# A fifth place for high parts during the attention of a two-layer decoder trunk

### Which function is being tuned?

```python
def diff_attention(xn, w_qkv, ..., w_o, lambda_init):
    q, k, v = jnp.split(xn @ w_qkv, 3, axis=-1)      # 8 heads; q and k in two halves of 64, v of 128
    ...
        s = jnp.einsum('bhcqd,bhckd->bhcqk', q_blk, k) * ATTN_SCALE
        a = jax.nn.softmax(jnp.where(causal, s, -jnp.inf), axis=-1)
        w = a[:, :, 0] - lam * a[:, :, 1]
        return jnp.einsum('bhqk,bhkv->bhqv', w, v)
    ...
    return (rmsnorm(o, sub_g) * (1.0 - lambda_init)).reshape(B, S, -1) @ w_o

def conv_glu_ffn(xn, w_up, conv_w, conv_b, w_down):
    u = causal_depthwise_conv3(xn @ w_up) + conv_b    # 1024 -> 2 * 2816
    gate, up = jnp.split(u, 2, axis=-1)
    return (jax.nn.silu(gate) * up) @ w_down          # 2816 -> 1024

def reference(x, p, ...):
    h = x
    for i in range(2):
        hn = rmsnorm(h, mix_norm_g[i])
        h = h + (diff_attention(hn, ...) if i == 0 else multiscale_pool(hn, ...))
        h = h + conv_glu_ffn(rmsnorm(h, ffn_norm_g[i]), w_up[i], ...)
        h = h + jax.nn.sigmoid(rmsnorm(h, ple_norm_g[i]) @ w_ple_gate[i]) * (p[i] @ w_ple_proj[i])
    return rmsnorm(h, final_norm_g)
```

### Which lines change?

There are five `w_hi` places from the start and two more after the attention, instead of four and two. The 8 KB in each partition come from the values (`v_hi`, `v_lo`), which now hold six heads: heads 6 and 7 are written over heads 0 and 1, which have been used by then. Behind the attention the 8 KB come from `gs`, the gated products of the feed-forward, which is now a ring of five blocks instead of 11 blocks. Splits look five units ahead in the feed-forward instead of four, and four instead of three in the loop over the heads. Elsewhere they look three ahead, as before. Two `up` units of layer 0 (the second half of steps 3 and 7) leave `NATIVE`, so they are split.

```diff
--- before.py
+++ after.py
@@ -51,8 +51,10 @@
 
 
 RAW = (9, 2, 1)
-HIGH = (4, 2, 0)
-AHEAD = 4
+HIGH = (5, 2, 0)
+AHEAD = 5
+G_HELD = 5
+V_HELD = 6 * V_DIM
 
 
 def plan():
@@ -86,7 +88,7 @@
 
 FIRST, N_UNITS = plan()
 
-NATIVE = {FIRST[f"up0.{i}"] + 1 for i in (3, 7)} | {FIRST[f"up1.{i}"] + 1 for i in range(1, BLOCKS) if i % 3}
+NATIVE = {FIRST[f"up1.{i}"] + 1 for i in range(1, BLOCKS) if i % 3}
 NATIVE |= {FIRST["wo"] + 2, FIRST["wo"] + 3, FIRST["pool"]} | {FIRST[f"up{layer}.0"] + half for layer in range(2) for half in range(2)}
 NATIVE |= {FIRST[f"down0.{BLOCKS - 2}"], FIRST[f"down0.{BLOCKS - 1}"], FIRST[f"down1.{BLOCKS - 2}"], FIRST[f"down1.{BLOCKS - 1}"]}
 NATIVE |= {FIRST["gate1"], FIRST["gate1"] + 1}
@@ -197,8 +199,8 @@
         stage = ExitStack()
         x_raw = sb("x_raw", [P, KT, SEQ], F32, stage)
         stage.close()
-        v_hi = sb("v_hi", [P, TT, D], F32R, attn)
-        v_lo = sb("v_lo", [P, TT, D], F32R, attn)
+        v_hi = sb("v_hi", [P, TT, V_HELD], F32R, attn)
+        v_lo = sb("v_lo", [P, TT, V_HELD], F32R, attn)
         inv_b = sb("inv_b", [P, SEQ], F32, attn)
         q_hi = sb("q_hi", [P, HEADS, T0], F32R, attn)
         q_lo = sb("q_lo", [P, HEADS, T0], F32R, attn)
@@ -217,7 +219,7 @@
 
         late = ExitStack()
         emb = [sb("emb0", [T0, D], F32, late), sb("emb1", [OWN, D], F32, late)]
-        gs = sb("gs", [P, 2 * BLOCKS, 2 * T0], F32R, late)
+        gs = sb("gs", [P, 2 * G_HELD, 2 * T0], F32R, late)
         u_sb = sb("u_sb", [T0, 2, 512], F32, late)
         conv = sb("conv", [P, 2, 4, T0], F32, late)
         silu = sb("silu", [P, 2, 2, T0], F32, late)
@@ -229,6 +231,7 @@
         h_shift = sb("h_shift", [T1, D], F32, late)
         h1 = sb("h1", [T1, D], F32, late)
         raw_and_low(range(RAW[0] + RAW[1], sum(RAW)), late)
+        w_hi += [sb(f"w_hi{HIGH[0] + HIGH[1] + s}", [P, UNIT], F32R, late) for s in range(HIGH[2])]
         late.close()
         h_own, half_sum, gate = h[0:OWN, :], emb[0][0:OWN, :], u_sb
 
@@ -313,6 +316,15 @@
 
             return gate[0:OWN, (0, 1, 1)[piece], (slice(0, 512), slice(0, 256), slice(256, 512))[piece]]
 
+        def down_unit(nb):
+
+            return FIRST[f"down{nb // BLOCKS}.{nb % BLOCKS}"]
+
+        def g_split(nb):
+
+            at = 2 * (nb % G_HELD)
+            return gs[:, at:at + 2, :]
+
         QUARTERS = [slice(k * 512, (k + 1) * 512) for k in range(4)]
 
         def quarter_of(unit, k):
@@ -342,6 +354,8 @@
         CONV_ROWS = (T0 - CONV + 1, OWN)
         CONV_AT = (CONV - 1, 0)
         V_COLUMNS = (slice(0, HALF), slice(HALF, HALF + 256), slice(HALF + 256, D))
+
+        V_PLACES = (slice(0, HALF), slice(HALF, HALF + 256), slice(0, 256))
 
         def value_out(part, t):
 
@@ -469,7 +483,7 @@
         def _(act):
             emitted = 2
 
-            def splits(n, ahead=HIGH[0] - 1):
+            def splits(n, ahead=3):
 
                 nonlocal emitted
                 while emitted <= min(n + ahead, N_UNITS - 1):
@@ -537,7 +551,7 @@
 
             def value_high(part, t):
                 act.wait_ge(v_mm, TT * part + t + 1)
-                act.activation(v_hi[:, t, V_COLUMNS[part]], value_out(part, t), ACT.Copy, scale=key_i[:, t:t + 1]).then_inc(vhi_done, 1)
+                act.activation(v_hi[:, t, V_PLACES[part]], value_out(part, t), ACT.Copy, scale=key_i[:, t:t + 1]).then_inc(vhi_done, 1)
 
             for part in range(2):
                 for t in range(TT):
@@ -588,7 +602,7 @@
                                    accum_out=sums[:, 2 * hd + c:2 * hd + c + 1]).then_inc(exp_done, 1)
 
             for i in range(HEADS):
-                splits(FIRST["k"] + i // 2)
+                splits(FIRST["k"] + i // 2, HIGH[0] - 1)
                 act.wait_ge(k32_done, i + 1)
                 if i >= 2:
                     act.wait_ge(s_mm, i - 1)
@@ -661,7 +675,9 @@
                         splits(here + 2, AHEAD)
                     if tiles and FIRST[f"down{layer}.{b}"] in SPLIT:
                         act.wait_ge(g32_done, nb + 1)
-                        act.activation(gs[:, 2 * b:2 * b + 2, at:at + rows_out], g32[:, b % 2, :, 0:rows_out], ACT.Copy).then_inc(ghi_done, 1)
+                        if nb >= G_HELD:
+                            act.wait_ge(unit_done, down_unit(nb - G_HELD) + 1)
+                        act.activation(g_split(nb)[:, :, at:at + rows_out], g32[:, b % 2, :, 0:rows_out], ACT.Copy).then_inc(ghi_done, 1)
                 if layer == 0:
                     splits(FIRST["gate0"] + 1, 0)
 
@@ -810,8 +826,8 @@
 
             def value_low(part, t):
                 dve.wait_ge(vhi_done, TT * part + t + 1)
-                dve.scalar_tensor_tensor(v_lo[:, t, V_COLUMNS[part]], value_out(part, t), key_i[:, t:t + 1],
-                                         v_hi[:, t, V_COLUMNS[part]].bitcast(F32), ALU.mult, ALU.subtract).then_inc(vlo_done, 1)
+                dve.scalar_tensor_tensor(v_lo[:, t, V_PLACES[part]], value_out(part, t), key_i[:, t:t + 1],
+                                         v_hi[:, t, V_PLACES[part]].bitcast(F32), ALU.mult, ALU.subtract).then_inc(vlo_done, 1)
 
             for part in range(2):
                 for t in range(TT):
@@ -964,8 +980,8 @@
                         splits(FIRST[f"down{layer}.{BLOCKS - 3}"], 0)
                     if tiles and FIRST[f"down{layer}.{b}"] in SPLIT:
                         dve.wait_ge(ghi_done, split_downs(nb))
-                        dve.tensor_tensor(gs[:, 2 * b:2 * b + 2, lo_at:lo_at + rows_out], g32[:, b % 2, :, 0:rows_out],
-                                          gs[:, 2 * b:2 * b + 2, at:at + rows_out].bitcast(F32), ALU.subtract).then_inc(glo_done, 1)
+                        dve.tensor_tensor(g_split(nb)[:, :, lo_at:lo_at + rows_out], g32[:, b % 2, :, 0:rows_out],
+                                          g_split(nb)[:, :, at:at + rows_out].bitcast(F32), ALU.subtract).then_inc(glo_done, 1)
                     if i < BLOCKS - 1:
                         splits(here + 2, AHEAD)
                     elif i == BLOCKS - 1 and layer == 0:
@@ -1247,7 +1263,7 @@
             def outputs(hd):
                 pe.wait_ge(wtlo_done, hd + 1)
                 dst = head_output(hd)
-                vc = slice(hd * V_DIM, (hd + 1) * V_DIM)
+                vc = slice(hd * V_DIM % V_HELD, hd * V_DIM % V_HELD + V_DIM)
                 for t in range(TT):
                     at = slice(t * T0, (t + 1) * T0)
                     pe.matmul(dst, wT_hi[:, hd % 2, at], v_hi[:, t, vc], start=t == 0, stop=False)
@@ -1379,7 +1395,7 @@
                                              start=False, stop=k == 2 * BLOCKS - 1)
                             continue
                         for j, (g_at, part) in enumerate(ways):
-                            last = pe.matmul(bank[4 + c][0:out_rows(m), :], gs[:, k, g_at],
+                            last = pe.matmul(bank[4 + c][0:out_rows(m), :], g_split(layer * BLOCKS + b)[:, kk, g_at],
                                              part(unit)[:, kk * D + c * HALF:kk * D + (c + 1) * HALF],
                                              start=k == 0 and j == 0, stop=False)
                     if c == 1:
```

### Where does the old version spend its time?

The page is one execution under the profiler, slowest core; times in us unless marked ns, Lnnn a source line. Parts: engine busy times, 40 slices in busy tenths (PEclk is TensorE's granted clock), DMA queues, the critical chain, the costliest instruction groups (busy, mean ns, idle before and its releaser), DMA issues.

```text
span 420.4 us, 5924 instructions; the slowest of 8 cores (417.6 to 420.4 us)
## 1 busy us (share of the span) xinstructions
PE 399.5 (95%) x1754; PEld 260.4 (62%) x1754; DVE 294.3 (70%) x485; ACT 255.2 (61%) x394; POOL 26.4 (6%) x48
## 2 busy tenths in 40 slices
PE   1999999999999999999999999999999999999991
PEld 1888868777779634656665665567446556565541
DVE  2474994577776564797896998574877679767465
ACT  4467872434556644687687867444577687754534
POOL 0065000000010002000000000200100000000000
PEclk9988998999999989988888889889988888888997
DMA  6999894320330899999999999996899999993001
GB/s 198 323 297 351 310 303 145 101 100 2 101 101 0 266 327 316 328 338 338 351 341 352 336 347 342 281 340 211 246 293 294 315 325 331 352 346 125 0 2 27
DMA packets 16376, 102.98 MB, mean 245 GB/s; under 512 B 2092, under 2 KB 2496, under 8 KB 4484
## 3 DMA queue, kind: packets, MB, share of 16 engines
q1 hardware_dynamic: 16024, 101.11, 73.2%
q0 software_dynamic: 240, 1.38, 1.2%
q10 hardware_dynamic: 80, 0.10, 0.1%
HBM read 102.06 MB, written 0.26 MB: 243 GB/s over the span
## 4 chain that ended last, share of the span: by engine, by line
PE 83%; DVE 6%; issue 4%; ACT 3%; DMA 1%; DVEq 0%; POOL 0%; SPq 0%; ACTq 0%; POOLq 0%
PE bank L1127 30%; PE bank L1124 15%; PE bank L1382 11%; PE bank L1378 4%; PE bank L1166 2%; PE bank L1168 2%; PE bank L1167 2%; PE bank L1184 2%; ACT e L586 2%; PE bank L1361 2%; PE bank L1186 2%; PE bank L1185 2%; PE bank L1281 1%; PE bank L1283 1%; PE bank L1282 1%
## 5 line engine op out<-in xcount | busy, mean ns | idle before, releaser
L751 DVE TENSOR_TENSOR w_lo<-w_raw,w_hi 128x2048 fp32r<-128x2048 f32 x69 | 156.7, 2286 | 16.5 <-ACT w_hi L483 16.5
L483 ACT ACTIVATE w_hi<-w_raw 128x2048 fp32r<-128x2048 f32 x69 | 131.6, 1908 | 4.9 <-DMA w_raw<-weights 3.0
L1127 PE MATMUL bank<-w_hi,xs 128*84 128x512 f32 (+1 forms) x328 | 120.4, 430 | 0.6 <-PE bank L1186 0.6
L1127 PEld LDWEIGHTS bank<-w_hi,xs 128*84 128x84 f32 (+1 forms) x328 | 53.0, 162 | 29.2 <-issue 2.0
L1127 PE MATMUL bank<-w_lo,xs 128*84 128x512 f32 (+1 forms) x164 | 69.2, 422 | 0.0
L1124 PE MATMUL bank<-w_raw,x 128*66 128x512 f32 (+2 forms) x136 | 67.4, 644 | 0.0
L1382 PE MATMUL bank<-w_hi,gs 128*84 128x512 f32 (+1 forms) x108 | 45.8, 465 | 0.0
L652 ACT ACTIVATE u_sb<-bank,small 84x512 f32<-84x512 f32 (+1 forms) x22 | 15.1, 685 | 46.1 <-PE bank L1124 28.9
L1124 PEld LDWEIGHTS bank<-w_raw,x 128*66 128x66 f32 (+2 forms) x136 | 20.4, 154 | 36.2 <-issue 34.2
L638 ACT ACTIVATE conv<-bank,cols 128x82 f32<-128x82 f32 (+1 forms) x88 | 29.0, 409 | 11.9 <-PE bank L1361 11.2
L1127 PEld LDWEIGHTS bank<-w_lo,xs 128*84 128x84 f32 (+1 forms) x164 | 26.5, 162 | 13.8 <-issue 1.2
(11 more groups left out here) (174 smaller groups left out, 563.9 us busy)
## 6 DMA issues: line engine op xcount, KB each, us to landing
w_raw<-weights SPq DMA_DIRECT2D x92, 1024.0 KB, 10.0
x_raw<-xT SPq DMA_DIRECT2D x8, 256.0 KB, 7.8
w_raw<-weights SPq DMA_DIRECT2D x4, 256.0 KB, 6.2
rows_sb<-rows POOLq DMA_DIRECT2D x1, 1008.0 KB, 13.3
h<-x_own SPq DMA_DIRECT2D x1, 336.0 KB
x<-xqT SPq DMA_DIRECT2D x1, 336.0 KB, 18.7
h<-h POOLq DMA_DIRECT2D x1, 256.0 KB, 5.8
cols<-columns SPq DMA_DIRECT2D x1, 176.0 KB, 18.4
```

The lines of the kernel that those rows point to most:

```text
L483: act.activation(high(m)[:, :], raw(m)[:, :], ACT.Copy).then_inc(hi_done, 1)
L751: dve.tensor_tensor(low(m)[:, :], raw(m)[:, :], high(m)[:, :].bitcast(F32), ALU.subtract).then_inc(lo_done, 1)
L1127: last = pe.matmul(dst, xs[:, k, x_at], part(unit)[:, kk * 512:(kk + 1) * 512], start=k == 0 and i == 0, stop=k == KT - 1 and i == len(way ...
```

### How fast was the old version?

| what | us |
|---|---|
| time before, median of 2 runs | 420.24 (419.67 to 420.81) |
| the profiled execution, its own time | 422.08 |
| its span, slowest core | 420.4 |
| busy: TensorE / VectorE / ScalarE | 399.5 / 294.3 / 255.2 |
| chain that ended last: TensorE / VectorE / ScalarE | 83% / 6% / 3% |

### What was expected?

The prediction took VectorE to bound the loop over the heads and TensorE the feed-forward of layer 0. It summed 420.2 + 2.2 - 0.2 - 2.1 = 420.1 us and said 420.0 us, between 417.6 and 422.6.

### What happened to the run time?

New time over old: 1.0088, so slower.

The changed kernel takes 424.86 us (median of 12 runs, 423.08 to 426.84) against 421.89 us for the kernel before (median of 11 runs): a ratio of 1.0088, 95% interval 1.0065 to 1.0111. It is slower: the medians lie 3.0 us apart, and the ratio, which is taken from means and leaves out the highest run of the kernel before (426.06 us), answers to 3.7 us. The prediction said 420.0 us, between 417.6 and 422.6.

What follows compares the result with a forecast made beforehand.

Steps and rivals of the forecast that it cites:

- The fourth split lengthens a turn of the loop: Loop over the heads, turn 2: a second split lengthens a turn already bound by VectorE by its full spacing, 2.2 us.
- The two halves cancel: Whole kernel: 2.2 us added in the loop against 0.2 us back behind it and 2.1 us back from two units.
- Two units give back 2.1 us: Feed-forward of layer 0: a native unit costs TensorE 4.20 us, a split one 3.15 us; two units save 2.1 us.
- A longer lead by itself gives nothing: Feed-forward of layer 0: looking further ahead gains nothing by itself, because TensorE waits for no split there.
- VectorE can follow, barely, with three splits in a step: Feed-forward of layer 0: three splits keep VectorE busy for 9.23 of a step's 9.80 us, so it keeps up.
- the slower outcome that the prediction named: Feed-forward: VectorE cannot hold 9.80 us for eight steps, TensorE waits about 0.4 us a step, ending at 423.3 us.
- 0.2 us given back behind the loop: Stretch behind the loop: one split fewer there removes TensorE's only wait for VectorE, 0.2 us.
- its base: Whole kernel: the time of the kernel before from which the forecast sum starts, 420.2 us.

### Why was the prediction wrong?

**The main cause.** The change puts a fourth split into VectorE's loop over the heads, and its first two splits fall into one turn. TensorE waits 2.85 us for VectorE there. That costs twice: 2.2 us of VectorE's time on every core (the turn takes 10.84 us instead of 8.64 us), and, on six of eight cores, a second loss behind the wait, because TensorE's granted clock falls from 1.00 to 0.50 for a part of the next turn, which takes 8.3 to 9.6 us instead of 6.7 us. The time is that of the slowest core. In the profiled execution that is the core with the longest stretch at half clock: core 4 spent 58.15 us in the loop instead of 53.02 us, and its span rose from 420.3 to 424.2 us, while cores 2 and 5, which kept their clock, rose by 0.5 and 0.1 us (core 5 also entered the loop 0.75 us earlier than before, which is luck). Two runs on another chip show that the wait is the cause of the drop: with the changed kernel's two splits left in place and 11 matmuls run during the wait, all eight cores kept 1.00 and did the next turn in 6.70 to 6.73 us; with the wait left empty there (and four units ahead in the feed-forward), four of eight cores needed 8.3 us. In the kernel before, where the wait at this place is 0.65 us, all eight do the next turn in 6.69 to 6.74 us. And the attention's part of the change alone, with the feed-forward as before, was 3.35 us slower on a third chip (400.55 against 397.2 us, the median span of all cores whose mean granted clock was above 0.97), while the feed-forward's part alone was 0.7 us slower.

The Trainium skill, page "TensorE: Matmul & The Clock Gate", section "What's actually happening", says of this clock that "the default state is throttled, and activity releases the throttle". The trace agrees: 0.50 behind a wait of 2.85 us on core 4, 0.96 in the last 2.9 us of the same turn. But the same wait left cores 2 and 5 at 1.00, so one wait gives a different loss on each core.

**Point by point.**

- The fourth split lengthens a turn of the loop that VectorE already bounds, by 2.2 us: right. 2.20 us in the trace, and 2.1 us between the run with the loop's lookahead put back (398.5 us) and the run with the split but no clock drop (400.6 us).
- "The two halves cancel", the loop's 2.2 us against 0.2 us behind it and 2.1 us in the feed-forward: this is the step that failed. The sum added a 2.2 us wait to TensorE's stream as if TensorE would come back from it as fast as it went in. What it left out is the clock: up to 9.57 - 6.69 = 2.9 us more on the slowest core, so that the loop, 2.2 us in the sum, measured 53.02 to 58.15 us, 5.13 us, on core 4.
- "Two units give back 2.1 us": this term was too large. At a granted clock of 0.81 a step that lost its native unit is 1.05 us shorter, as forecast (10.85 to 9.80 us between evacuations on core 4). But the granted clock elsewhere did not stay as it was: behind the native unit of step 7 it had been 0.87 in step 8, and without it 0.81, which takes back 0.5 us; on core 4 the layer's first steps ran at 0.81 instead of up to 0.99, 0.85 us. Between the first and the last evacuation of layer 0 the eight cores gained 0.2 to 1.7 us. Why the clock moved there is open.
- "A longer lead by itself gives nothing": it is not free at the start, and no net cost is shown. Looking five ahead puts one more 1.9 us split on ScalarE between the first two evacuations of layer 0, beside the one of a unit that was native before. On four cores of the first chip TensorE waited 1.2 to 1.5 us for late evacuations. At the full clock the first two evacuations came 7.2 us apart with five ahead and 5.8 us with four, but the whole layer's evacuations took 79.7 us with either.
- VectorE can follow, barely, with three splits in a step: right at the clock of the first chip, where it was busy for 8.87 us of a 9.80 us step and TensorE waited for no low part on any core. So the slower outcome that the prediction named, TensorE waiting for low parts up to 423.3 us, is nearer to the measured 424.86 us in number only. It is not right at a full clock. Where the chip granted 1.00 in layer 0, TensorE's step shrank to 8.6 us, VectorE's stayed at 9.1 us, and the two units split alone gained nothing (median span 397.95 against 397.35 us; ratio 1.0014, interval 0.9954 to 1.0075).
- 0.2 us given back behind the loop: it is too small to be seen. From the loop to the first evacuation of layer 0 the cores moved by -0.49 to +0.42 us.

A smaller part of the distance to the forecast lies in its base: the kernel before took 421.89 us over 11 runs, not the 420.24 us of the first two, 1.65 us less.

What stays open: the saving on the two units and the loss in the loop were separated by runs only at the full clock, where the changed kernel itself was not run; at 0.81 they rest on one trace of the kernel before and one of the kernel after.

### What carries over to other kernels?

Before you add work to an engine on whose result TensorE waits, look at how long TensorE will stand still in one piece: with one split in a turn the wait was 0.65 us and the clock stayed, with two it was 2.85 us and the clock of what followed fell by half on four to six of eight cores. Giving TensorE something to do in the wait kept the clock; spreading the splits one to a turn should do so too, but was not tried here. And weigh work moved from TensorE to VectorE at both clocks: at 0.81 a native unit cost 1.05 us more than a split one, of which the granted clock took back about half, and at 1.00 the same trade gained nothing, because VectorE had become the limit.

### What did the hardware show that I had not expected?

One and the same wait of 2.85 us dropped the clock on six of eight cores in one execution, on four and on five in executions of two other kernels with the same loop, and the stretch at half clock behind it cost 1.6 us on most of them and 2.9 us on one.

The first chip granted 0.81 in most steps of layer 0 on cores 4 to 7 and 0.90 on average; two other chips granted 1.00 there to undisturbed cores and 0.99 on average; the kernel before had core spans of about 397 us on those, and of 417.6 to 420.4 us on the first. The Trainium skill, page "TensorE: Matmul & The Clock Gate", section "Seeing it yourself", says that a die goes to 13/16 of the clock once three of its cores run dense matmuls. The first chip's 0.81 agrees with that. The other chips differ, with all eight cores at work and 1.00 granted in the feed-forward, and what limits a step with three splits there is VectorE.
